# A new order of places in a software-pipelined DeltaNet stage, with N as one product and ln(beta) in the decay's exponent

## Chip, cores, metric

The program runs on the 8 cores of one Trainium2 chip, one launch for the whole layer. The time is device microseconds of the slowest core; a kernel's figure is the median of its runs. The profile shows one execution on its slowest core, here core 4.

## What is computed

One layer on 2048 tokens of 1024 features: a norm, one input projection, two groups of heads beside each other, an output projection, and an MLP. The change touches the second group, the gated DeltaNet (four heads of 128), and the places of the first group's index selection (the 256 best keys of a query) and rotary work. Cut to what matters:

```python
beta  = sigmoid(b)
g     = -exp(a_log) * softplus(a + dt_bias)
gc    = cumsum(g)                                   # within a chunk
decay = exp(where(incl, gc[:, None] - gc[None, :], -inf))
m     = where(strict, (k * beta) @ k.T * decay, 0)
u, w  = solve(m + eye, [v * beta, k * beta * exp(gc)])
# over the chunks, one after the other
v_new = u - w @ state
o     = (q * exp(gc)) @ state + (q @ k.T * decay) @ v_new
state = state * exp(g_last) + (k * exp(g_last - gc)).T @ v_new
```

## The kernel before

Each core owns 256 of the 2048 tokens. The sequence that a core sees is laid out so that its own tokens are the last two of 16 tiles of 128 tokens, and it computes the DeltaNet's state over all earlier tiles by itself. Three stages run one after the other: the input projection with the convolution, the gates and the index scores (to 391 us in the profile); `deltanet_and_selection`, which is stage 2 (391 to 771); and attention with the output projection and the MLP (771 to the end).

In stage 2 every engine walks the same list. A round r goes through the 20 places of `ROUND` in order; a place's name says what it does, and `LAG` says for which tile, t = r - lag. Nothing is reordered at run time: each engine takes its instructions in the order of the places and waits on semaphores. There are 16 tiles and 19 rounds, since the tail lags three rounds behind. The places, by letter:

- f0 to f6, front of tile t: the squares' sum (`ssk`), the transposition of v, the normed k (`kn`), the product kk = kn kn^T of four heads, the decay X = exp(-gb + gcum), N = kk * beta * X, N's transposition and its lower part LT. N goes to DRAM by SyncE (`f5`). For the own tiles the query's side comes with it (`qn`, `att`, its transposition).
- p0, q0, s1, s2, a triangular solve on GpSimd (POOL): the diagonal blocks of N, 16 by 16, are fetched from DRAM (`q0`), solved on POOL (`p0`, lines 1148 and on), turned on TensorE and ScalarE, stored, and fetched again as `Dinv` and `Y` (`s1`, `s2`).
- m0 to m4: the inverse of the whole tile is built from those blocks by doubling: E = LT Dinv and F, then Z1, E2, F2, Z2, E4, the transposition of kn (kT), and Z3.
- a0 to a3, the tail, the only part in which one tile waits for the one before: kS = kn state, r (line 1523, VectorE), vnew = Z r, and the state's update (line 1535); own tiles give their output too.

A product of four heads is eight TensorE instructions in one bank of PSUM (line 1196, `heads`), a transposition four (line 1203), and the copy out of a bank is one instruction of ScalarE (line 1343) or VectorE.

Two kinds of other work are put into the gaps of this list by `SidePlan`. The rotary work has six units in rounds 1 to 8: "load" (SyncE), "low", "cos" and "add" (VectorE), "sin" (POOL), "round" (ScalarE), and for the first two units "aq_out", a store of 1 MB to `aqT` by SyncE. Their places are given relative to names: "load" at m0, "low" and "cos" at a0, "add" at f4, "round" at s2, and "aq_out" as many places behind "low" as m0 has in the list (5, so place 6). The selection finds the threshold of the index scores bit by bit, 31 probes on ScalarE for one half of the queries and 31 on VectorE for the other, each a pass over some 2000 columns, three per round at the places of `PROBE_AT`, rounds 0 to 10. Behind them, at f4 of rounds 11 to 17, VectorE does the steps "fix", "value", "ties" and "bias".

The gates are made in stage 1 while the projection runs: ScalarE and VectorE pass `gcum`, `glast`, `beta` and the softplus between them, counted by the semaphores `gate_act` and `gate_dve`.

Of the kernel before, what the change touches and what calls it, by code (L numbers as in the profile page):

```python
# [5 lines left out]
fp32 = mybir.dt.float32  # L6
# [5 lines left out]
ALU = mybir.AluOpType  # L12
ACT = mybir.ActivationFunctionType

P = 128
# [6 lines left out]
B_HEADS, BD = 4, 128  # L22
# [11 lines left out]
R_W, R_B, R_A = 0, IDX_HEADS, IDX_HEADS + B_HEADS  # L34
# [155 lines left out]
def projection_and_scores(nc, S, OWN, a, projT, early, blocks):  # L190
# [4 lines left out]
    NT, NO, H = S // P, OWN // P, B_HEADS  # L195
# [4 lines left out]
    with ExitStack() as ctx:  # L200
# [11 lines left out]
        stage, conv_out = sb("stage", [P, SR, 512]), sb("conv_out", [P, CR, 512])  # L212
        sq = conv_out[:, :, :].rearrange("p (u k) s -> p u k s", u=2)
        ident, triu, score = [early[n] for n in "ident triu score".split()]
        gcum, beta, nbeg, etail, egl = [early[n] for n in "gcum beta nbeg etail egl".split()]
        zeros = score[:, 1, 0:B_HEADS * P]
        ikeys = sb("ikeys", [P, S], f32r)
        iq_hi, iq_lo = sb("iq_hi", [P, NO, IDX_HEADS, P], f32r), sb("iq_lo", [P, NO, IDX_HEADS, P], f32r)
# [91 lines left out]
        def _(sp):  # L310
# [28 lines left out]
            def side(s):  # L339
                for what, n in index.at("sp", s):  # L340
                    if what == "table":
                        if n >= 2:
                            users = [j for j, (kind, i, _, _) in enumerate(index.units) if i == n - 2 and kind == "ik" or n == 2 and kind == "iq"]
                            sp.wait_ge(by_sin, max(users) + 1)
                            sp.wait_ge(by_cos, max(users) + 1)
                        for k, name in enumerate(("cosT", "sinT")):
                            sp.dma_start(table[:, n % 2, k, :], a[name][:, cols(n)]).then_inc(table_in[n % 2], 16)
                    elif what == "values_out":
                        sp.wait_ge(v_low, n + 1)
                        sp.dma_start(blocks[4][:, plan.blocks[n]], vals[:, :, :, :].rearrange("p c g d -> p (c g d)").bitcast(fp32)).then_inc(v_out, 16)  # L350
                    elif what == "bar":
                        sp.dma_start(score[:, 0, :], a["bar"].to_broadcast([P, S])).then_inc(bar_in, 16)
                    else:
                        sp.wait_ge(gate_act, 7)
                        sp.dma_start(blocks[3].rearrange("t (h p) -> (t h) p", p=P), gates_T[:, :]).then_inc(gates_out, 16)

            n = RAW
# [70 lines left out]
        def _(dve):  # L428
# [60 lines left out]
            def gates(k):  # L489

                if k == 0:
                    dve.wait_ge(small_done, NB)
                    dve.wait_ge(const_in, 96)
                    gs.do(nc.vector.tensor_tensor(sp_a[:, :, :], sm[:, :, R_A:R_A + H], dtb[:, :].unsqueeze(1).to_broadcast([P, NT, H]), ALU.add))
                    gs.do(nc.vector.scalar_tensor_tensor(out=sp_b[:, :, :], in0=sp_a[:, :, :], scalar=-1.0, in1=sp_a[:, :, :],
                                                        op0=ALU.mult, op1=ALU.min))
                elif k == 1:
                    dve.wait_ge(gate_act, 4)
                    gs.do(nc.vector.scalar_tensor_tensor(out=sp_a[:, :, :], in0=sp_a[:, :, :], scalar=0.0, in1=sp_b[:, :, :],
                                                        op0=ALU.max, op1=ALU.add))  # L500
                    gs.do(nc.vector.scalar_tensor_tensor(out=gate[:, :, :], in0=sp_a[:, :, :], scalar=-1.0,
                                                        in1=alog[:, :].unsqueeze(1).to_broadcast([P, NT, H]), op0=ALU.mult, op1=ALU.mult))
                    gs.do(nc.vector.tensor_scalar(beta[:, :, :], beta[:, :, :], 1.0, None, ALU.add))
                    gs.do(nc.vector.reciprocal(beta[:, :, :], beta[:, :, :]))
                elif k == 2:
                    dve.wait_ge(gate_act, 6)
                    gs.do(nc.vector.tensor_tensor(etail[:, :, :], glast[:, :, :], gcum[:, :, :], ALU.subtract))
                else:
                    dve.wait_ge(gate_act, 8)
# [63 lines left out]
        def _(act):  # L573
# [89 lines left out]
            def gates(k):  # L663

                if k == 0:
                    ga.do(nc.scalar.activation(alog[:, :], alog[:, :], ACT.Exp))
                    ga.do(nc.scalar.activation(beta[:, :, :], sm[:, :, R_B:R_B + H], ACT.Exp, scale=-1.0))
                    act.wait_ge(gate_dve, 2)
                    ga.do(nc.scalar.activation(sp_b[:, :, :], sp_b[:, :, :], ACT.Exp))
                    ga.do(nc.scalar.activation(sp_b[:, :, :], sp_b[:, :, :], ACT.Ln, bias=one_col[:, :]))  # L670
                elif k == 1:
                    act.wait_ge(gate_pe, 1)
                    ga.do(nc.scalar.activation(flat(gcum), side_bank[:, 0:NT * H], ACT.Copy))
                    ga.do(nc.scalar.activation(flat(glast), side_bank[:, NT * H:2 * NT * H], ACT.Copy))
                else:
                    act.wait_ge(gate_pe, 2)
                    ga.do(nc.scalar.activation(gates_T[:, :], side_bank[0:NT * H, 2 * NT * H:2 * NT * H + P], ACT.Copy))
                    ga.do(nc.scalar.activation(egc[:, :, :], gcum[:, :, :], ACT.Exp))
                    ga.do(nc.scalar.activation(egl[:, :, :], glast[:, :, :], ACT.Exp))
                    act.wait_ge(gate_dve, 7)  # L680
                    ga.do(nc.scalar.activation(etail[:, :, :], etail[:, :, :], ACT.Exp))
# [59 lines left out]
        def _(pe):  # L741
# [32 lines left out]
            def side(s):  # L774
                for what, n in index.at("pe", s):
# [33 lines left out]
                                                    start=True, stop=True)  # L809
                        last.then_inc(turn_done, 1)  # L810
                    elif what == "gates" and n == 0:
                        pe.wait_ge(gate_dve, 4)
                        pe.wait_ge(v_low, NB)
                        nc.tensor.matmul(side_bank[:, 0:NT * H], triu[:, :], flat(gate), start=True, stop=True)
                        nc.tensor.matmul(side_bank[:, NT * H:2 * NT * H], ones[:, :], flat(gate), start=True, stop=True).then_inc(gate_pe, 1)
                    elif what == "gates":
                        pe.wait_ge(gate_act, 6)
                        nc.tensor.transpose(side_bank[0:NT * H, 2 * NT * H:2 * NT * H + P], flat(gcum), ident[:, :]).then_inc(gate_pe, 1)
                    else:
                        o, x, h = index.pieces[n]  # L820
# [2 lines left out]
                        if n < 3:  # L823
                            pe.wait_ge(small_done, NB)
                            pe.wait_ge(v_low, NB)
                            pe.wait_ge(gate_act, 7)
# [12 lines left out]
                side(u)  # L839


ROUND = "p0 a0 f0 a1 f1 m0 a2 f2 m1 f3 m2 a3 f4 f5 s1 m3 q0 m4 s2 f6".split()
STAGES = len(ROUND)
FRONT, MID, TAIL = range(3)
LAG = {"f": 0, "q": 0, "p": 1, "s": 1, "m": 2, "a": 3}
B16 = 16
NB16 = P // B16

# [1 line left out]
BLOCK_STEP = B16 * P + B16  # L850
HEAD_STEP = NB16 * BLOCK_STEP

PROBE_AT = {"act": ("f0", "f3", "m2"), "dve": ("a0", "m1", "f4")}
FAR = 1.0e30


# [86 lines left out]
def deltanet_and_selection(nc, S, OWN, topk, projT, consts, blocks, kept):  # L943
# [9 lines left out]
    with ExitStack() as ctx:  # L953
# [5 lines left out]
        gcum, beta, nbeg, etail, egl = [kept[n] for n in "gcum beta nbeg etail egl".split()]  # L959
# [68 lines left out]
        def run_rounds(steps, extra):  # L1028

            for r in range(NT + LAG["a"]):  # L1030
                for m, s in enumerate(ROUND):
                    t = r - LAG[s[0]]
                    if 0 <= t < NT:
                        steps(t, s)
                    extra(STAGES * r + m)
# [260 lines left out]
        def _(act):  # L1296
# [34 lines left out]
            def steps(t, s):  # L1331
# [37 lines left out]
                if s == "f3":  # L1369
                    po("X")  # L1370
                    for h in range(H):
                        last = nc.scalar.activation(T("X", t)[:, h, :], T("X", t)[:, h, :], ACT.Exp, scale=-1.0, bias=gcum[:, t, h:h + 1])
                    step(last)
                if s == "s1":
                    act.wait_ge(solved, t + 1)
# [31 lines left out]
        def _(dve):  # L1407
# [68 lines left out]
            def steps(t, s):  # L1476
# [14 lines left out]
                if s == "f4":  # L1491
                    pe("kk")
                    ac("D")
                    if t:
                        dve.wait_ge(n_out, 16 * t)
                    for h in range(H):
                        last = nc.vector.scalar_tensor_tensor(out=T("N", t)[:, h, :], in0=bank("kk")[:, h, :], scalar=beta[:, t, h:h + 1],
                                                              in1=T("X", t)[:, h, :], op0=ALU.mult, op1=ALU.mult)
                    step(last)
                    if is_own(t):  # L1500
                        pe("att")
# [509 lines left out]
def program(nc, S, OWN, a, projT, blocks, outT):  # L2011
    topk = min(TOPK_MAX, S // 4)
    with ExitStack() as ctx:
        early = {n: ctx.enter_context(nc.sbuf_tensor("e_" + n, [P, P], fp32)) for n in "ident triu upper_far off16".split()}
        early |= {n: ctx.enter_context(nc.sbuf_tensor("e_" + n, [P, S // P, B_HEADS], fp32)) for n in "gcum beta nbeg etail egl".split()}
# [102 lines left out]
```

## Time and profile before

| what | us |
|---|---|
| median of 3 runs | 1142.48 |
| lowest, highest run | 1141.49, 1199.59 |
| the profiled execution, its time | 1134.93 |
| the profiled execution, span on core 4 (slowest) | 1133.1 |
| spans of the 8 cores | 1114.9 to 1133.1 |
| mean granted clock of TensorE on the cores | 0.935 to 0.942 |
| TensorE busy in the span | 943.9 (83%) |
| VectorE, ScalarE, POOL busy | 698.3, 649.0, 458.0 |

The span runs from the first to the last instruction of a core. The median lies 7.5 us above the execution whose rows are shown. Busy shares are means over three stages with different limits; stage 2 has to be read by itself.

### The profile page before, as it was taken

How to read it: one execution, taken by the hardware profiler on the slowest of the kernel's cores; microseconds unless marked ns; L12 is line 12 of the kernel's file. 1: busy time of each engine (PE TensorE's matmuls, PEld its weight loads, DVE VectorE, ACT ScalarE, POOL GpSimd, SP SyncE). 2: the span in 40 equal slices, each digit the busy share in tenths (PEclk: the TensorE clock that was granted, in tenths of full speed). 3: DMA queues.
4: the chain of work that ended last, by engine and by line, in shares of the span. 5: the costliest groups of instructions: out<-in, count | busy, mean ns of one | idle time of the engine just before them, and what ended most of it. 6: DMA issues, size and time to landing. Idle time of an engine off the chain costs nothing. (4 is left out here: it accounts for less than half of the span.)

```text
span 1133.1 us, 17126 instructions; the slowest of 8 cores (1114.9 to 1133.1 us)
## 1 busy us (share of the span) xinstructions
PE 943.9 (83%) x5917; PEld 817.3 (72%) x5917; DVE 698.3 (62%) x1265; ACT 649.0 (57%) x1202; POOL 458.0 (40%) x645
## 2 busy tenths in 40 slices
PE   4979899999999746577878778665888889999996
PEld 3757678888888625566767667663666789999996
DVE  4667455657554585888886644644888545555543
ACT  5444346767666466688887445223766545455442
POOL 2220437567554346665655564300100033344440
PEclk9889989999999957998999989996999999999999
DMA  6727656563444346865524331205100144555551
GB/s 192 225 90 198 205 169 183 172 212 113 144 145 142 102 91 116 223 162 137 144 72 108 94 85 32 53 1 204 39 1 2 60 145 163 174 177 178 199 191 38
DMA packets 121445, 146.71 MB, mean 129 GB/s; under 512 B 32560, under 2 KB 86416, under 8 KB 120592
## 3 DMA queue, kind: packets, MB, share of 16 engines
q1 hardware_dynamic: 115024, 135.66, 42.0%
q10 hardware_dynamic: 6336, 9.96, 2.5%
q8 instruction: 48, 0.79, 0.3%
q14 instruction: 37, 0.30, 0.1%
HBM read 123.02 MB, written 22.58 MB: 128 GB/s over the span
## 5 line engine op out<-in xcount | busy, mean ns | idle before, releaser
L288 POOL TENSOR_TENSOR wl<-e_front,wh 128x1024 fp32r<-128x1024 f32 x53 | 129.7, 2448 | 204.8 <-ACT wh L605 204.6
L769 PE MATMUL ps<-xh,wh 128*128 128x512 f32 (+1 forms) x480 | 180.7, 377 | 18.8 <-DVE xl L303 13.2
L1635 POOL TENSOR_TENSOR m_wl<-m_raw,m_wh 128x1024 fp32r<-128x1024 f32 x38 | 91.9, 2418 | 247.7 <-ACT m_wh L1792 247.7
L771 PE MATMUL ps<-xh,wl 128*128 128x512 f32 (+1 forms) x480 | 176.7, 368 | 0.0
L770 PE MATMUL ps<-xl,wh 128*128 128x512 f32 (+1 forms) x480 | 176.7, 368 | 0.0
L769 PEld LDWEIGHTS ps<-xh,wh 128*128 128x128 f32 x480 | 92.9, 194 | 40.4 <-issue 16.6
L479 DVE SCALAR_TENSOR_TENSOR conv_out<-ps,cw,conv_out 128x511 f32<-128x511 f32 (+3 forms) x108 | 77.5, 718 | 69.7 <-ACT conv_out L625 67.0
L770 PEld LDWEIGHTS ps<-xl,wh 128*128 128x128 f32 x480 | 93.1, 194 | 14.3 <-issue 0.5
L771 PEld LDWEIGHTS ps<-xh,wl 128*128 128x128 f32 x480 | 92.7, 193 | 14.8
L1732 PE MATMUL m_ps<-m_ah,m_wh 128*128 128x256 f32 x320 | 93.9, 293 | 3.9 <-DVE m_al L1971 2.9
L1792 ACT ACTIVATE m_wh<-m_raw 128x1024 fp32r<-128x1024 f32 x72 | 75.6, 1050 | 35.0 <-DMA m_raw<-w_units 35.0
L1733 PE MATMUL m_ps<-m_al,m_wh 128*128 128x256 f32 x320 | 91.7, 286 | 0.0
L1734 PE MATMUL m_ps<-m_ah,m_wl 128*128 128x256 f32 x320 | 91.7, 286 | 0.0
L1732 PE MATMUL m_ps<-m_th,m_wh 128*128 128x256 f32 x256 | 72.6, 283 | 1.1 <-DVE m_tl L1978 1.1
L1152 POOL TENSOR_TENSOR g_prod<-g_sys,g_sol 32x14 f32<-32x14 f32 (+6 forms) x224 | 65.4, 292 | 17.6
L1432 DVE TENSOR_SCALAR_CACHE_REDUCE g_junk<-e_score,g_trial 128x2048 int8<-128x2048 f32 x31 | 72.4, 2336 | 0.0
L1733 PE MATMUL m_ps<-m_tl,m_wh 128*128 128x256 f32 x256 | 72.4, 283 | 0.0
L1734 PE MATMUL m_ps<-m_th,m_wl 128*128 128x256 f32 x256 | 72.4, 283 | 0.0
L1154 POOL TENSOR_TENSOR g_sol<-g_sol,g_prod 32x14 f32<-32x14 f32 (+6 forms) x224 | 63.6, 284 | 17.5
L1732 PEld LDWEIGHTS m_ps<-m_ah,m_wh 128*128 128x128 f32 x320 | 62.4, 195 | 5.8 <-issue 2.9
L605 ACT ACTIVATE wh<-e_front 128x1024 fp32r<-128x1024 f32 x54 | 56.8, 1056 | 14.4 <-ACT conv_out L641 10.1
L548 DVE SCALAR_TENSOR_TENSOR e_score<-ps,w_idx,e_score 128x512 f32<-128x512 f32 (+1 forms) x64 | 46.9, 733 | 27.4 <-ACT ps L709 21.8
(256 smaller groups left out, 2406.3 us busy)
## 6 DMA issues: line engine op xcount, KB each, us to landing
m_raw<-w_units SPq DMA_DIRECT2D x72, 512.0 KB, 3.9
e_front<-w_proj SPq DMA_DIRECT2D x54, 512.0 KB, 4.5
x_raw<-xT SPq DMA_DIRECT2D x32, 512.0 KB, 6.9
projT<-conv_out ACTq DMA_DIRECT2D x32, 256.0 KB, 3.9
e_front<-projT SPq DMA_DIRECT2D x32, 256.0 KB, 5.7
e_front<-gates_dram SPq DMA_DIRECT2D x16, 256.0 KB, 5.2
n_dram<-g_N SPq DMA_DIRECT2D x16, 256.0 KB, 2.4
g_Dinv<-dinv_dram SPq DMA_DIRECT2D x16, 256.0 KB, 3.0
```

What stands on the lines that cost most here:

```text
L288: engine.tensor_tensor(wl[:, n % WR], w_raw[:, n % RAW], wh[:, n % WR].bitcast(fp32), ALU.subtract).then_inc(done, 1)
L479: ins = nc.vector.scalar_tensor_tensor(out=out[:, skip:w], in0=acc[:, halo + skip - back:halo + w - back], scalar=cw[:, k, CONV - 1 - back ...
L769: nc.tensor.matmul(acc, high[:, k, :], part(xh), start=(k == 0), stop=False)
L770: nc.tensor.matmul(acc, high[:, k, :], part(xl), start=False, stop=False)
L771: last = nc.tensor.matmul(acc, low[:, k, :], part(xh), start=False, stop=(k == KC - 1))
L1152: st.do(nc.gpsimd.tensor_tensor(part, n[:, j + 1:, j:j + 1].to_broadcast(shape), sol[:, j:j + 1, 0:j].to_broadcast(shape), ALU.mult))
L1432: pick.do(nc.vector.tensor_scalar(low, s, own(trial).bitcast(fp32), None, ALU.is_ge, ALU.add, accum_out=own(count)))
L1635: engine.tensor_tensor(wl[:, n % RING, :], raw[:, n % RAW, :], wh[:, n % RING, :].bitcast(fp32), ALU.subtract).then_inc(done, 1)
L1732: nc.tensor.matmul(dst, hi, x_hi, start=first, stop=False)
L1733: nc.tensor.matmul(dst, hi, x_lo, start=False, stop=False)
L1734: return nc.tensor.matmul(dst, lo, x_hi, start=False, stop=last)
L1792: nc.scalar.activation(wh[:, n % RING, :], raw[:, n % RAW, :], ACT.Copy).then_inc(w_hi, 1)
```

## The change

Four things change.

1. `ROUND`, the order of the places. The tail no longer starts the round; m2 and m3 do, then the front's first products, then the tail with the later front places among it, and m0, s1, m1 close the round.
2. `LAG`: m2, m3 and m4 work on the tile three rounds back; m0 and m1 stay two back. So a tile's doubling is cut between two rounds, and the tail is in the round of m2 to m4.
3. `PROBE_AT` names other places. The places that `SidePlan` takes from names move with the list: "low" and "cos" stay at a0 (now place 5), "add" at f4 (11), "round" at s2 (19), "load" at m0 (now 13), "aq_out" 13 places behind "low" (now 18).
4. N of a tile that isn't own becomes one multiplication of 512 columns, kk times X, instead of four of 128 columns with beta as scalar; beta is put into X by the exponent's bias, ln(beta) + gcum instead of gcum. For that the gates make ln(beta) = min(b, 0) - ln(1 + exp(-|b|)) (`gln`) by one more operation of VectorE, and beta itself as exp(gln) in place of 1/(1 + exp(-b)). Own tiles keep N in four, since their att needs the decay without beta.

```diff
-ROUND = "p0 a0 f0 a1 f1 m0 a2 f2 m1 f3 m2 a3 f4 f5 s1 m3 q0 m4 s2 f6".split()
+ROUND = "p0 m2 f0 m3 f1 a0 m4 f2 a1 f3 a2 f4 a3 m0 f5 s1 q0 m1 f6 s2".split()
-LAG = {"f": 0, "q": 0, "p": 1, "s": 1, "m": 2, "a": 3}
+LAG = {"f": 0, "q": 0, "p": 1, "s": 1, "m": 3, "a": 3, "m0": 2, "m1": 2}
-PROBE_AT = {"act": ("f0", "f3", "m2"), "dve": ("a0", "m1", "f4")}
+PROBE_AT = {"act": ("f0", "f3", "m1"), "dve": ("m2", "a1", "f5")}
...
-                    t = r - LAG[s[0]]
+                    t = r - LAG.get(s, LAG[s[0]])
...
 # VectorE, the gates (sm[R_B] is b)
+                    raw_beta = sm[:, :, R_B:R_B + H]
+                    gs.do(nc.vector.scalar_tensor_tensor(out=gln[:, :, :], in0=raw_beta, scalar=-1.0, in1=raw_beta, op0=ALU.mult, op1=ALU.min))
...
-                    gs.do(nc.vector.tensor_scalar(beta[:, :, :], beta[:, :, :], 1.0, None, ALU.add))
-                    gs.do(nc.vector.reciprocal(beta[:, :, :], beta[:, :, :]))
+                    gs.do(nc.vector.scalar_tensor_tensor(out=gln[:, :, :], in0=sm[:, :, R_B:R_B + H], scalar=0.0, in1=gln[:, :, :],
+                                                        op0=ALU.min, op1=ALU.subtract))
...
+                    gs.do(nc.vector.tensor_tensor(gln[:, :, :], gln[:, :, :], gcum[:, :, :], ALU.add))
...
 # ScalarE, the gates
-                    ga.do(nc.scalar.activation(beta[:, :, :], sm[:, :, R_B:R_B + H], ACT.Exp, scale=-1.0))
-                    act.wait_ge(gate_dve, 2)
+                    act.wait_ge(gate_dve, 3)
+                    ga.do(nc.scalar.activation(gln[:, :, :], gln[:, :, :], ACT.Exp))
                     ga.do(nc.scalar.activation(sp_b[:, :, :], sp_b[:, :, :], ACT.Exp))
                     ga.do(nc.scalar.activation(sp_b[:, :, :], sp_b[:, :, :], ACT.Ln, bias=one_col[:, :]))
+                    ga.do(nc.scalar.activation(gln[:, :, :], gln[:, :, :], ACT.Ln, bias=one_col[:, :]))
...
                     ga.do(nc.scalar.activation(flat(glast), side_bank[:, NT * H:2 * NT * H], ACT.Copy))
+                    ga.do(nc.scalar.activation(beta[:, :, :], gln[:, :, :], ACT.Exp))
...
 # stage 2, ScalarE, place f3
-                        last = nc.scalar.activation(T("X", t)[:, h, :], T("X", t)[:, h, :], ACT.Exp, scale=-1.0, bias=gcum[:, t, h:h + 1])
+                        last = nc.scalar.activation(T("X", t)[:, h, :], T("X", t)[:, h, :], ACT.Exp, scale=-1.0,
+                                                    bias=(gcum if is_own(t) else gln)[:, t, h:h + 1])
...
 # stage 2, VectorE, place f4
-                    for h in range(H):
+                    for h in range(H if is_own(t) else 0):
                         last = nc.vector.scalar_tensor_tensor(out=T("N", t)[:, h, :], in0=bank("kk")[:, h, :], scalar=beta[:, t, h:h + 1],
                                                               in1=T("X", t)[:, h, :], op0=ALU.mult, op1=ALU.mult)
+                    if not is_own(t):
+                        last = nc.vector.tensor_tensor(T("N", t), bank("kk"), T("X", t), ALU.mult)
```

The counts that the gates' semaphores are waited for are raised by the added operations.

## Rows read from the trace of the kernel before

**Rows 1.** Windows on core 4: us, busy us per engine (instructions), granted clock, DMA share, GB/s.

```profile
391.00:450.80 59.80, 28.92 (x130) 22.14 (x130) 40.24 (x67) 37.61 (x76) 31.41 (x71) 0.63 0.52 95
450.80:559.70 108.90, 77.04 (x550) 68.84 (x550) 94.01 (x161) 87.92 (x178) 65.32 (x155) 0.94 0.67 165
559.70:616.20 56.50, 43.61 (x330) 39.17 (x330) 45.43 (x90) 49.05 (x103) 29.83 (x91) 0.97 0.36 90
616.20:633.00 16.80, 14.11 (x110) 12.56 (x110) 8.83 (x22) 9.08 (x22) 10.16 (x31) 1.00 0.41 105
616.20:771.00 154.80, 113.78 (x814) 100.85 (x814) 78.86 (x148) 64.13 (x146) 65.38 (x184) 0.93 0.22 57
162.30:190.00 27.70, 27.70 (x125) 22.85 (x125) 18.81 (x28) 19.59 (x32) 20.44 (x14) 1.00 0.51 145
```

**Rows 2.** Waits of stage 2, 391 to 771: total us, times, longest.

```profile
PE g_ps L1203 <- DVE g_N L1497: 33.4, 16, 3.1
...
PE g_ps L1196 <- DMA g_Y<-y_dram: 16.9, 6, 6.1
```

**Rows 3.** Timeline of round 11: start, duration; in brackets the wait before.

```profile
616.39 1.10 PE L1207 MATMUL g_ps<-g_sq,k_ones 128*128 128x512 f32 x2 [0.64 <-DVE g_LT L1506]
...
619.78 1.06 PE L1196 MATMUL g_ps<-g_LT,g_Dinv 128*128 128x128 f32 x8
...
620.68 1.06 PE L1196 MATMUL g_ps<-g_vnew,g_kt 128*128 128x128 f32 x8
...
621.77 1.12 DVE L1535 SCALAR_TENSOR_TENSOR g_state<-g_state,e_egl,g_ps 128x128 f32<-128x128 f32 x4 [4.49 <-PE g_ps L1196]
...
628.31 0.66 PE L1203 MATMUL g_ps<-e_ident,g_N 128*128 128x128 f32 x4 [1.82 <-DVE g_N L1497]
...
630.55 1.16 PE L1196 MATMUL g_ps<-g_Z,g_E 128*128 128x128 f32 x8 [0.25 <-ACT g_E L1343]
```

**Rows 4.** Groups by form on VectorE, 616 to 650: busy us, mean ns, idle.

```profile
L1497 DVE SCALAR_TENSOR_TENSOR g_N<-g_ps,e_beta,g_X 128x128 f32<-128x128 f32 x8 | 2.2, 343 | 0.0
...
L1506 DVE TENSOR_TENSOR g_LT<-g_ps,e_off 128x512 f32<-128x512 f32 x2 | 1.4, 682 | 0.0
```

**Rows 5.** Timeline: a probe on VectorE, a probe on ScalarE and its successor.

```profile
549.03 2.33 DVE L1432 TENSOR_SCALAR_CACHE_REDUCE g_junk<-e_score,g_trial 128x2048 int8<-128x2048 f32 x1
...
559.47 1.90 ACT L1308 ACTIVATE g_act_junk<-e_score,g_trial 128x1920 int8<-128x1920 f32 x1
...
562.16 0.60 ACT L1343 ACTIVATE g_vnew<-g_ps 128x512 f32<-128x512 f32 x1
```

**Rows 6.** Timeline of ScalarE where the gates are made.

```profile
177.40 1.28 ACT L678 ACT_TABLE_LOAD   x1
```

**Rows 7.** Timeline of VectorE in a round with the search for ties.

```profile
664.81 4.15 DVE L1449 TENSOR_TENSOR_SCAN g_rot<-k_bias 128x1920 f32<-128x1920 bf16 x1
...
671.25 0.69 DVE L1517 TENSOR_TENSOR g_Z<-g_Z,g_ps 128x512 f32<-128x512 f32 x1
```

**Rows 8.** Timeline of round 3: SyncE's issues, N, and ScalarE's rounding.

```profile
453.11 0.47 SPq L185 DMA_DIRECT2D g_rot<-projT  x1
...
458.62 1.49 SPq L1095 DMA_DIRECT2D aqT<-g_aq  x1
...
464.36 1.12 DVE L1497 SCALAR_TENSOR_TENSOR g_N<-g_ps,e_beta,g_X 128x128 f32<-128x128 f32 x4
...
470.99 1.06 ACT L1329 ACTIVATE g_aq<-g_rot 128x1024 fp32r<-128x1024 f32 x1 [0.97 <-DMA aqT<-g_aq]
```

**Rows 9.** Timeline of TensorE behind two gaps.

```profile
491.16 0.66 PE L1203 MATMUL g_ps<-e_ident,g_N 128*128 128x128 f32 x4 [2.74 <-DVE g_N L1497]
...
591.59 1.11 PE L1203 MATMUL g_ps<-e_ident,g_N 128*128 128x128 f32 x4 [3.07 <-DVE g_N L1497]
...
592.50 1.91 PE L1196 MATMUL g_ps<-g_E,g_F 128*128 128x128 f32 x8
```

**Rows 10.** Window on core 4, columns as in group 1.

```profile
592.50:594.20 1.70, 1.70 (x9) 1.70 (x9) 1.63 (x4) 1.07 (x3) 0.00 (x0) 0.50 0.71 170
```

More of the change, by code:

```diff
@@ L214, in projection_and_scores @@
         ident, triu, score = [early[n] for n in "ident triu score".split()]
-        gcum, beta, nbeg, etail, egl = [early[n] for n in "gcum beta nbeg etail egl".split()]
+        gcum, beta, nbeg, etail, egl, gln = [early[n] for n in "gcum beta nbeg etail egl gln".split()]
         zeros = score[:, 1, 0:B_HEADS * P]
@@ L353, in side @@
                     else:
-                        sp.wait_ge(gate_act, 7)
+                        sp.wait_ge(gate_act, 9)
                         sp.dma_start(blocks[3].rearrange("t (h p) -> (t h) p", p=P), gates_T[:, :]).then_inc(gates_out, 16)
@@ L496, in gates @@
                                                         op0=ALU.mult, op1=ALU.min))
+                    raw_beta = sm[:, :, R_B:R_B + H]
+                    gs.do(nc.vector.scalar_tensor_tensor(out=gln[:, :, :], in0=raw_beta, scalar=-1.0, in1=raw_beta, op0=ALU.mult, op1=ALU.min))
                 elif k == 1:
-                    dve.wait_ge(gate_act, 4)
+                    dve.wait_ge(gate_act, 5)
                     gs.do(nc.vector.scalar_tensor_tensor(out=sp_a[:, :, :], in0=sp_a[:, :, :], scalar=0.0, in1=sp_b[:, :, :],
@@ L502, in gates @@
                                                         in1=alog[:, :].unsqueeze(1).to_broadcast([P, NT, H]), op0=ALU.mult, op1=ALU.mult))
-                    gs.do(nc.vector.tensor_scalar(beta[:, :, :], beta[:, :, :], 1.0, None, ALU.add))
-                    gs.do(nc.vector.reciprocal(beta[:, :, :], beta[:, :, :]))
+                    gs.do(nc.vector.scalar_tensor_tensor(out=gln[:, :, :], in0=sm[:, :, R_B:R_B + H], scalar=0.0, in1=gln[:, :, :],
+                                                        op0=ALU.min, op1=ALU.subtract))
                 elif k == 2:
-                    dve.wait_ge(gate_act, 6)
+                    dve.wait_ge(gate_act, 8)
                     gs.do(nc.vector.tensor_tensor(etail[:, :, :], glast[:, :, :], gcum[:, :, :], ALU.subtract))
+                    gs.do(nc.vector.tensor_tensor(gln[:, :, :], gln[:, :, :], gcum[:, :, :], ALU.add))
                 else:
-                    dve.wait_ge(gate_act, 8)
+                    dve.wait_ge(gate_act, 10)
                     gs.do(nc.vector.scalar_tensor_tensor(out=nbeg[:, :, :], in0=beta[:, :, :], scalar=-1.0, in1=egc[:, :, :],
@@ L811, in side @@
                     elif what == "gates" and n == 0:
-                        pe.wait_ge(gate_dve, 4)
+                        pe.wait_ge(gate_dve, 5)
                         pe.wait_ge(v_low, NB)
@@ L816, in side @@
                     elif what == "gates":
-                        pe.wait_ge(gate_act, 6)
+                        pe.wait_ge(gate_act, 7)
                         nc.tensor.transpose(side_bank[0:NT * H, 2 * NT * H:2 * NT * H + P], flat(gcum), ident[:, :]).then_inc(gate_pe, 1)
@@ L825, in side @@
                             pe.wait_ge(v_low, NB)
-                            pe.wait_ge(gate_act, 7)
+                            pe.wait_ge(gate_act, 9)
                             pe.wait_ge(lowered, len(index.units))
@@ L958, in deltanet_and_selection @@
         gg, ln_qk = sb("gg", [P, 1]), sb("ln_qk", [P, 1])
-        gcum, beta, nbeg, etail, egl = [kept[n] for n in "gcum beta nbeg etail egl".split()]
+        gcum, beta, nbeg, etail, egl, gln = [kept[n] for n in "gcum beta nbeg etail egl gln".split()]
         rot, table = sb("rot", [P, 2, 2, 1024]), sb("table", [P, 2, 2, 1024])
@@ L2014, in program @@
         early = {n: ctx.enter_context(nc.sbuf_tensor("e_" + n, [P, P], fp32)) for n in "ident triu upper_far off16".split()}
-        early |= {n: ctx.enter_context(nc.sbuf_tensor("e_" + n, [P, S // P, B_HEADS], fp32)) for n in "gcum beta nbeg etail egl".split()}
+        early |= {n: ctx.enter_context(nc.sbuf_tensor("e_" + n, [P, S // P, B_HEADS], fp32)) for n in "gcum beta nbeg etail egl gln".split()}
         early["front"] = ctx.enter_context(nc.sbuf_tensor("e_front", [P, 6 * B_HEADS * P], fp32))
```

## The prediction, made before the changed kernel ran

> **What bounds the kernel now.** I read the windows first, cut where the state step r runs, because the change lies in one stage of three. The projection ahead of it keeps TensorE busy without a gap where the gates are made (27.7 of 27.7 us), and the stage in question, 391 to 771, does not: 28.9 of 59.8 us while it fills, 77.0 of 108.9 in the five rounds with rotary work, 43.6 of 56.5 in the next three [rows 1]. There ScalarE (49.1 of 56.5) is the fullest engine, with VectorE near it. In round 11, the first without probes, TensorE works 14.1 of 16.8 us: it is the bound there, with gaps. So the stage has three regimes, and a new order must be priced in each.
>
> The waits name the gaps. TensorE waits 33.4 us in 16 times for N, since the transposition of N stands between F2, Z2 and E4; and 16.9 us in six times for Y coming back from DRAM, the longest 6.1 [rows 2]. In round 11 the three gaps are 0.64 us for LT, 1.82 for N and 0.25 for the copy of E4 [rows 3].
>
> **The durations.** A product of four heads starts 0.90 us after the one before (619.78 to 620.68), and its reader starts 1.1 after it (620.68 to 621.77) [rows 3]. N takes 4 x 0.343 us, a VectorE operation of 512 columns 0.682, which occupies the engine some 0.6 of it [rows 4]. A probe holds ScalarE 2.69 us (559.47 to 562.16); one of VectorE lasts 2.33 [rows 5]. With these I follow the loop that closes on itself in each regime of the new order. These are estimates from rows.
>
> **The gates.** Sigmoid by logarithm adds one operation on VectorE and two on ScalarE, each some 0.3 us. Beta's exponential now comes with glast, a few places after a SiLU; before, an exponential in that position drew a table load of 1.28 us [rows 6], and the next SiLU another. So some 2.6 us more of ScalarE, and transposition, gate store and first score products wait on it by name. I take zero: TensorE has no gap for 27 us there [rows 1]. Without that cover it would cost 2.6; below zero nothing is in reach, as nothing gets shorter.
>
> **N as one product.** 1.37 - 0.68 = 0.7 us of duration, 0.45 of occupancy, in 14 rounds (the two own tiles keep four). Alone in the old order that would be up to 6 us, because N is waited for in each round. In the new order it hardly counts: the state product, E and F stand ahead of N's transposition, and TensorE reaches it 0.2 us before N.
>
> **Rounds without probes.** In the new order one tile's F2, Z2, E4, Z3 start a round and E, F, Z1, E2 of the next tile end it. The loop: F2 to its copy 1.1, copy 0.5, square 0.6, its sum 1.0, E4 0.9, kT and vT 0.5 each, kS to its reader 1.1, r 1.0, Z3's sum 0.7, then on TensorE without a gap vnew, kk, state, E, F at 0.9, N's transposition 0.7 with its wait, Z1 and E2 0.9 each: 14.9 against 16.8.
>
> Selection now lies between N and Z1's sum instead of between N and Z3's. The search for ties holds VectorE 6.4 us (664.81 to 671.25) [rows 7], the value step 5.2 by the same kinds. Z1's sum then comes late, Z2 waits for it, and the next round is 2.1 and 3.3 us longer. Own tiles add 5.3 (second norm product with its logarithm, qn, att, two more transpositions, N still in four).
>
> From r of round 11 to the end: what is left of that round behind r, 17.1 - 8.5 (by my loop r stands 8.5 into it, and the last probe makes it 17.1 instead of 14.9), then 14.9, 17.0, 23.5 and 20.8 for the own rounds, 15.3, 22.7 and 18.3 to drain. The sum is 141.1, against 154.8 in the window to 771, of which 0.7 lies behind the last operation: **-13**. Round 17 is long because a tile's Z2 must wait out the last ties and the own output is then in its chain; the extra lag of m2 to m4 gives that part nothing.
>
> **Rounds with probes, 8 to 10.** ScalarE closes the loop: copy E2 0.5, probe 2.7, copy F2 0.5, square 0.6, sum 1.0, E4 0.9, kT and vT 1.0, kS 1.1, r 1.0, Z3's sum 0.7, vnew 1.1, copy 0.5, X's exponential 1.2, probe 2.7, copy E 0.6, Z1 0.9, E2 1.1: 18.1. N is not in it. Round 8 has a rest of rotary work, 0.5. Three rounds 54.8 against 56.5: **-1.7**.
>
> **Rounds 3 to 7.** Here ScalarE has a rounding (0.95) after its third probe and VectorE has "low" and "cos" (1.25 and 1.15) behind r, and Z3's sum now stands right behind those, where before it was ahead of them. 18.1 + 3.35 = 21.4, times five 107 against 108.9: the gain of the Y wait (m0 now comes nine places later) is paid back by that sum.
>
> The moved steps carry DMAs. SP's load of rotary rows now waits for "low" at place 5 of the round and goes out some 6 us ahead of N's store, where it had 11 (issue 453.11, N 464.36); the next tile's "sin" on POOL and with it the solve come later, still ahead of the place where ScalarE needs the solution, by under 1 us. And the store aqT, issued four places behind the load before, is now behind q0, at place 18; ScalarE's rounding of the second unit waits for it at place 19. In the trace that rounding stood 0.97 us for a store issued at 458.62 and done at 470.99 [rows 8]. That one is a **new wait**: behind it on ScalarE are the copy of F2, the square and a probe, and behind those TensorE's E4. Bounds: 0 (landed) and 12.4 (row) less the 2.7 probe. I take the megabyte at the window's 165 GB/s [rows 1], 6.4, with 3.5 for SP's place behind N's landing, less the probe: 7.1, nearest to the row. Sum 114.1 against 108.9: **+5.2**.
>
> **Fill, 391 to 450.8.** The norm product of tile 2 already goes ahead; now its kk and N do too, instead of standing behind E of tile 0, which waits 6.1 us for Y [rows 2]. But a probe of ScalarE moves behind the solution's transposition, 2.7 us. 6.1 - 2.7 = 3.4; bounds 0 and -6.1; I take **-3**.
>
> **Allowance.** My loops run at full clock and without chance delays. Behind a gap of 3.07 us N's transposition took 1.11 instead of 0.66 and E4 1.91 instead of 1.06, 1.3 us together, at a granted clock of 0.50 [rows 9, 10]. The mean clock of the stage's parts (0.92 to 0.97) says that such falls stay; the old rounds contain them, mine don't. One in every fourth of 16 rounds: **+5**.
>
> Sum: 0 - 3 + 5.2 - 1.7 - 13 + 5 = -7.5 us. The span 1133.1 becomes 1125.6 and the profiled execution's 1134.9 becomes 1127.4. The median of the runs is 7.5 us above that execution, with the same program; the forecast is for the median, 1142.5 - 7.5 = **1135**. A measurement of this kernel can tell about 2%, 23 us, from no change.
>
> **Rivals.** *The stage takes the whole gain* (chance 0.25). aqT has landed in time, the fill gains all 6, the clock stays up: -6 - 1.9 - 1.7 - 13 = -22.6, so 1120. For it: six waits for Y and sixteen for N go [rows 2]. Against: ScalarE is already at 49 of 56 us [rows 1], and no order shortens that.
>
> *The clock falls in each probe round* (0.2). The new order lets TensorE stand 2.6 to 2.9 us between Z2 and the norm product, because the square on ScalarE is behind a probe. In the trace the clock went from 2.4 to 1.2 GHz behind a gap of 3.07, and behind one of 2.74 it did not [rows 9, 10]. Eight rounds at 1.3 us plus 3 for the rest, in place of the 5: +0.9, so 1143, no change. The Trainium skill, page "TensorE: Matmul & The Clock Gate", section "Why this matters for your kernels", advises against idle gaps between bursts of matmuls, because the array falls back to the half rate; by that rule this rival would be the forecast. The trace bears it out only in part.
>
> *Late loads stop the solve* (0.1), the end on the other side. With the load behind "low", the 2 MB of a unit land up to 4 us later than I think; "sin" blocks POOL, the solve ends behind ScalarE's place for it, and each us beyond 20 into the round counts whole. Rounds 4 to 6 at 4 us, and aqT at the row's 12.4: -7.5 + 12 + 5.3 = +9.8, so 1152, slower. It decides once the solve ends later than 20 us after F2; I have it at 19 to 20.7.
>
> *The forecast* has 0.4; 0.05 lies outside. Its own range is 1126 to 1144. The range of 8 in 10 reaches from 1115 to 1153. Faster by over 2% (under 1120) is something under half of the first rival and a bit of the outside, 0.17; slower by over 2% (above 1165) 0.05, since even the third rival stops short of it.
>
> **What would show it.** Right: rounds 11 to 13 at 15 to 17 us from r to r; probe rounds near 18.5; TensorE's waits for Y gone and those for N under 8 us; one wait of ScalarE for aqT of some 5 to 8 us; four fewer VectorE operations per N at 0.68; two more table loads near 167 us with TensorE still full. Wrong: probe rounds well under 18 (the loop through ScalarE is not what closes) or over 19.5 with a half clock; drain over 57 us from r of tile 13; a solve that ScalarE waits for.

## The result: 2.3% slower, and where the time is in the profile after

The changed kernel took 1166.4 us (median of 4 runs, 1161.5 to 1172.8) against 1142.0 for the one before: a ratio of 1.0233, with a 95% interval of 1.0161 to 1.0306. The ratio is that of the means, without the one run of the kernel before that was slow (1199.6 us). So the kernel is slower beyond the noise; whether by more than 2%, the runs leave open. The forecast was 1135, and the time lies above its own range (to 1144) and above the range of 8 in 10 (to 1153).

The profiled execution took 1167.6 us, with a span of 1165.8 on core 5. On cores 4 and 5 the third stage ran at a lower granted clock, 0.89, and took 377 and 379 us where the other cores took 360 to 363; on cores 2 and 3 the first stage did (0.91), and they reached stage 2 at 403 and 401 us, the others at 391 to 396. So stages are compared by the median of the eight cores. Stage 2 is cut by the starts of r on each core; it is counted from its first TensorE instruction (396.2 on core 4 before, behind the 391 of [rows 1]) to its last operation:

| stage 2, median of 8 cores, us | before | after | forecast of the difference | measured |
|---|---|---|---|---|
| fill, to tile 0's r | 52.5 | 53.9 | -3 | +1.4 |
| rounds 3 to 7, r to r | 105.0 | 126.8 | +5.2 | +21.8 |
| rounds 8 to 10 | 57.1 | 60.2 | -1.7 | +3.1 |
| r of round 11 to the end | 154.2 | 153.2 | -13 | -1.0 |
| clock falls, allowance | | | +5 | (within the rows above) |
| all of stage 2 | 368.2 | 394.8 | -7.5 | +26.6 |

Medians of parts do not add up to the median of the whole: the four rows give +25.3. Of the +21.8, 9.9 us lie in round 3 alone (19.2 to 29.1), the rest in rounds 4 to 7 (85.3 to 96.7 together). The other two stages are unchanged apart from the clock. First the windows of core 5, cut at the same places as [rows 1], and the one where the gates are made (columns as there):

```profile
391.10:443.40 52.30, 28.48 (x131) 21.20 (x132) 38.13 (x54) 38.25 (x78) 33.20 (x81) 0.65 0.65 130
443.40:572.00 128.60, 87.38 (x552) 78.42 (x551) 93.39 (x145) 88.02 (x179) 63.82 (x166) 0.83 0.55 139
572.00:633.50 61.50, 46.78 (x332) 42.36 (x331) 41.37 (x75) 46.83 (x99) 25.17 (x79) 0.92 0.39 75
633.50:648.50 15.00, 13.88 (x112) 12.70 (x112) 8.53 (x18) 8.58 (x23) 6.56 (x19) 1.00 0.45 95
633.50:786.50 153.00, 113.10 (x816) 101.06 (x815) 78.11 (x139) 63.01 (x145) 69.07 (x168) 0.92 0.24 52
160.00:190.00 30.00, 30.00 (x134) 24.79 (x133) 18.91 (x28) 22.97 (x38) 24.83 (x15) 1.00 0.54 176
```

The granted clock tells a part of it. In rounds 3 to 7 it is 0.83 on this core where it was 0.94 on core 4 [rows 1], in rounds 8 to 10 it is 0.92 against 0.97; core 4 had the highest of all in rounds 3 to 7 before, and the medians of the eight cores are 0.85 against 0.92 and 0.91 against 0.94. TensorE is busy 10 us longer in rounds 3 to 7 with as many matmuls. Round 11, at full clock, is 15.0 us long against 16.8 before: the new order is as fast there as forecast.

The waits of stage 2 on core 5 (total us, times, longest):

```profile
PE g_ps L1212 <- ACT g_sq L1358: 37.6, 12, 8.5
...
PE g_ps L1201 <- DVE g_Z L1525: 31.4, 16, 4.6
PE g_ps L1201 <- DVE g_Z L1517: 20.2, 10, 4.3
...
PE g_ps L1208 <- DVE g_N L1506: 4.8, 6, 2.3
...
ACT g_aq L1334 <- DMA aqT<-g_aq: 4.6, 1, 4.6
```

The waits of [rows 2] are all but gone: those for N fell from 33.4 us to 4.8, and none for Y is left. Three others head TensorE's list now, 89 us together: the norm product waits for the square, vnew for Z3's sum (L1525), Z2 for Z1's sum (L1517).

One round with rotary work, core 5, rounds 5 to 6 (start, duration; in brackets the wait before):

```profile
497.09 1.12 DVE L1531 SCALAR_TENSOR_TENSOR g_r<-g_ps,e_nbeg,g_vb 128x128 f32<-128x128 f32 x4 [5.73 <-ACT g_sq L1362]
...
498.24 1.55 DVE L1478 TENSOR_TENSOR k_keys<-g_rot,k_keys 64x1024 fp32r<-64x1024 f32 x1
...
499.82 1.23 DVE L1468 TENSOR_TENSOR g_rot<-g_rot,g_table 128x1024 f32<-128x1024 f32 x1
...
500.97 0.68 DVE L1525 TENSOR_TENSOR g_Z<-g_Z,g_ps 128x512 f32<-128x512 f32 x1
...
501.79 1.15 PE L1201 MATMUL g_ps<-g_r,g_Z 128*128 128x128 f32 x8 [3.90 <-DVE g_Z L1525]
...
502.76 1.90 PE L1201 MATMUL g_ps<-g_kn 128*128 128x128 f32 x8
...
514.18 1.13 PE L1201 MATMUL g_ps<-g_Z,g_E 128*128 128x128 f32 x8 [2.62 <-DVE g_Z L1517]
...
517.44 1.92 PE L1201 MATMUL g_ps<-g_E,g_F 128*128 128x128 f32 x8
...
521.51 1.13 DVE L1531 SCALAR_TENSOR_TENSOR g_r<-g_ps,e_nbeg,g_vb 128x128 f32<-128x128 f32 x4 [2.77 <-PE g_ps L1201]
```

"low" (L1478) and "cos" (L1468) stand between r and Z3's sum, so vnew waits 3.90 us; behind that wait the product kk takes 1.90 us, where [rows 3] has 1.06 for such a product. Behind the second gap, ahead of Z2, E4 takes 1.92, and the granted clock there is 0.50, which is 1.2 of 2.4 GHz:

```profile
517.40:519.50 2.10, 2.10 (x11) 2.06 (x10) 1.28 (x4) 1.04 (x5) 1.63 (x7) 0.50 0.69 210
```

So there are two falls in this round, and it is 24.4 us long.

### The profile page after: what moved, and what is told of

It is laid out like the page before. It is cut to its first block and busy times, and to the rows that moved or that the text cites. A ratio compares the mean times of both kernels' runs of the same rounds, so it can differ in the third digit from the quotient of the medians.

```text
span 1165.8 us, 17111 instructions; the slowest of 8 cores (1146.5 to 1165.8 us)
## 1 busy us (share of the span) xinstructions
PE 967.5 (83%) x5917; PEld 841.4 (72%) x5917; DVE 691.9 (59%) x1224; ACT 651.2 (56%) x1206; POOL 459.6 (39%) x645
## 5 line engine op out<-in xcount | busy, mean ns | idle before, releaser
L1740 PE MATMUL m_ps<-m_ah,m_wh 128*128 128x256 f32 x320 | 98.7, 308 | 3.7 <-DVE m_al L1979 2.7
L1741 PE MATMUL m_ps<-m_al,m_wh 128*128 128x256 f32 x320 | 96.2, 301 | 0.0
L1742 PE MATMUL m_ps<-m_ah,m_wl 128*128 128x256 f32 x320 | 96.2, 301 | 0.0
L1157 POOL TENSOR_TENSOR g_prod<-g_sys,g_sol 32x14 f32<-32x14 f32 (+6 forms) x224 | 71.8, 321 | 17.5
L1740 PE MATMUL m_ps<-m_th,m_wh 128*128 128x256 f32 x256 | 75.6, 295 | 1.1 <-DVE m_tl L1986 1.1
L1741 PE MATMUL m_ps<-m_tl,m_wh 128*128 128x256 f32 x256 | 75.5, 295 | 0.0
L1742 PE MATMUL m_ps<-m_th,m_wl 128*128 128x256 f32 x256 | 75.5, 295 | 0.0
L1740 PEld LDWEIGHTS m_ps<-m_ah,m_wh 128*128 128x128 f32 x320 | 68.4, 214 | 5.7 <-issue 3.0
L1741 PEld LDWEIGHTS m_ps<-m_al,m_wh 128*128 128x128 f32 x320 | 68.7, 215 | 0.2
L1742 PEld LDWEIGHTS m_ps<-m_ah,m_wl 128*128 128x128 f32 x320 | 68.6, 215 | 0.0
```

The costliest lines, as they stand in the source:

```text
L1157: st.do(nc.gpsimd.tensor_tensor(part, n[:, j + 1:, j:j + 1].to_broadcast(shape), sol[:, j:j + 1, 0:j].to_broadcast(shape), ALU.mult))
L1740: nc.tensor.matmul(dst, hi, x_hi, start=first, stop=False)
L1741: nc.tensor.matmul(dst, hi, x_lo, start=False, stop=False)
L1742: return nc.tensor.matmul(dst, lo, x_hi, start=False, stop=last)
```

## The experiments

All times of a kernel are beside runs of the kernel before on the same chip; the stage rows are medians of eight cores of one profiled execution, so they have no interval.

**The two halves of the change.** First N and the gates alone, in the old order; then the order alone.

```diff
 # n_only: the changed kernel with
+ROUND, LAG, PROBE_AT of the kernel before
 # order_only: the kernel before with
+ROUND, LAG, PROBE_AT of the changed kernel
```

> The order, lags and probe places of before, with only N as one product and ln(beta) in the gates. Theory A (N stands on the path of each round in the old order, where TensorE waited 33.4 us in 16 times for it): 14 rounds lose 0.45 to 0.7 us each, 5 to 9 us less than before, near 1135. Theory B (the wait for N ends when something else does, or the longer gates cost as much): within 3 us of before, 1142. If the added gate operations were on the path of the projection, up to 2.6 us more.

Measured: 1139.1 us, ratio 1.0003 (0.9948 to 1.0058), no difference that can be told. Stage 2 shows 364.1 us against 368.2, and the waits for N 24.0 us in 14 times where [rows 2] has 33.4 in 16:

```profile
PE g_ps L1208 <- DVE g_N L1506: 24.0, 14, 3.2
```

That is somewhat under what theory A asked, and B in the time: the shortening of N is seen in the wait, and some 4 us of it come out between two single executions.

> The new order, lags and probe places with the old N (four operations) and the old gates. Theory A (the order alone makes the kernel slower, and N hardly counts in it): 1163 to 1170, rounds 3 to 7 at 24 to 25 us from r to r. Theory B (the gates or the new N cost): near 1142, with rounds 3 to 7 near 21.

Measured: 1159.4 us, ratio 1.0222 (1.0134 to 1.0310); rounds 3 to 7 together 127.4 us, stage 2 397.1. The time lies a little under theory A's band, but beside the runs of its own chip the ratio is the changed kernel's. Theory A: the order makes all of the loss. Stage 2 is 2.3 us longer than with the new N, a difference that two single executions don't tell from none.

**The rotary steps.** "low" and "cos" moved from a0 to m3.

```diff
-            low = b + STAGES + at("a0")
+            low = b + STAGES + at("m3")
-            self.put("dve", b + at("a0"), "cos", i)
+            self.put("dve", b + at("m3"), "cos", i)
-                self.put("sp", low + at("m0"), "aq_out", i)
+                self.put("sp", b + STAGES + at("a0") + at("m0"), "aq_out", i)
```

> The changed kernel, but VectorE's low and cos of a rotary unit stand at m3, ahead of r, where VectorE idles 2.7 us, and no more between r and Z3's sum; the store of aqT keeps its place. Theory A (these two steps make Z3's sum, and with it vnew, late, and the gap of 3.7 us ahead of vnew lets the clock fall): the gap goes to 1.0, rounds 4 to 7 go from 24.2 to 21 or 22, 10 to 14 us less than the changed kernel, about 1154. Theory B (ScalarE's loop or the late sum of Z1 closes the round anyway): 24 us stays, less than 3 us in all.

Measured: 1142.0 us, ratio 1.0056 (1.0017 to 1.0094). By the ratios that is some 20 us under the changed kernel, more than theory A asked. Rounds 4 to 7 went from 96.7 us to 85.6 together, 21.4 each; stage 2 from 394.8 to 376.2. On core 4 the wait of vnew is the 1.0 us of rounds without rotary work, and the one gap left, ahead of the norm product, still brings the half clock:

```profile
510.58 2.08 PE L1212 MATMUL g_ps<-g_sq,k_ones 128*128 128x512 f32 x2 [3.14 <-ACT g_sq L1358]
517.87 1.13 PE L1201 MATMUL g_ps<-g_r,g_Z 128*128 128x128 f32 x8 [1.01 <-DVE g_Z L1525]
```

**The clock.** Idle products of two constants keep TensorE at work in its gaps.

```diff
+            def fill(n):
+                for k in range(n * H):
+                    nc.tensor.matmul(fill_ps[:, k % H, :], ident[:, :], off16[:, :], start=True, stop=True)
                 if s == "f0":
+                    if 2 <= t <= 10:
+                        fill(2)
                     ac("sq")
 # and fill(3) at a1 ahead of the wait for r, fill(2) at m2 ahead of the wait for E2, tiles 0 to 5
```

> The changed kernel with idle products of constants on TensorE (into a bank that nothing reads) in its three gaps: 2 x 0.9 us ahead of the norm product in rounds 2 to 10, 2.7 us ahead of vnew and 1.8 us ahead of Z2 in the rounds with rotary work. Theory A (the gaps let the clock fall, and the slow products behind them are on the path): E4 takes 1.06 instead of 1.9 us, rounds 8 to 10 go from 20.1 to 18.7, rounds 3 to 7 from 24.2 to 22.5, 10 to 14 us less than the changed kernel. Theory B (the slow products lie beside a longer chain, or the clock does not follow the gaps): rounds unchanged within 0.3 us, or longer by what the idle products add.

Measured: 1154.9 us, ratio 1.0190 (1.0069 to 1.0312). The time alone does not tell this from the changed kernel; the stage does. Stage 2 lost 14.0 us, 394.8 to 380.8, and is shorter on each core than on any core of the changed kernel: rounds 4 to 7 went from 24.2 us each to 21.8, rounds 8 to 10 from 60.2 to 56.5 at a granted clock of 1.00 where it was 0.91. Theory A. What is left over the kernel before is mostly round 3, 30.9 us, whose gap ahead of the norm product (7.05 us on core 4) the filling does not close. This also splits the price of the two rotary steps: at full clock rounds 4 to 7 take 21.8 us each with the steps at a0, and 20.7 with them at m3 and the filling at f0 (below). That puts the steps' own time on the path at some 1.1 of the 2.8 us a round, an estimate, and the rest at the fall that they bring. On core 4 the products behind the filled gaps run at full clock:

```profile
519.28 1.12 PE L1217 MATMUL g_ps<-g_sq,k_ones 128*128 128x512 f32 x2
...
520.24 1.05 PE L1202 MATMUL g_ps<-g_E,g_F 128*128 128x128 f32 x8
...
619.35 1.12 PE L1217 MATMUL g_ps<-g_sq,k_ones 128*128 128x512 f32 x2 [2.75 <-ACT g_sq L1369]
620.31 1.05 PE L1202 MATMUL g_ps<-g_E,g_F 128*128 128x128 f32 x8
```

The last two rows are of round 11, which has no filling any more. There the clock happened to hold through a gap of 2.75 us, and that round was as short as the filled ones.

**The store aqT**, put one place behind "low" in the kernel with the rotary steps at m3.

```diff
-                self.put("sp", b + STAGES + at("a0") + at("m0"), "aq_out", i)
+                self.put("sp", b + STAGES + at("f1"), "aq_out", i)
```

> The run with low and cos at m3, and the store aqT issued at f1, one place behind them, no more 13 places later behind q0. Theory A (ScalarE's rounding of the second unit waits for that store, which SyncE issues late): the round from tile 0's r to tile 1's goes from 26.2 us to 21, and nothing else moves: 5 us less than the run with low and cos at m3. Theory B (the store is slow because of what else the DMA engines move): the wait stays, 24 us or more in that round.

Measured: 1142.6 us, ratio 1.0057 (0.9977 to 1.0138), so not to be told in the time; round 3 went from 26.2 us to 20.9, and is 20.6 in the next kernel, which keeps the edit. Theory A for that round: 5.3 us, in the one round in which ScalarE's rounding waited for the store. But something else moved too: rounds 4 to 7 took 87.7 us together where they took 85.6, and ScalarE waits 1.8 to 3.9 us for a solve in them on each core, where it waited 0.2 at most. In the changed kernel the wait for the store stands on core 5 as:

```profile
458.20 0.48 SPq L1100 DMA_DIRECT2D aqT<-g_aq  x1
...
464.28 1.06 ACT L1334 ACTIVATE g_aq<-g_rot 128x1024 fp32r<-128x1024 f32 x1 [4.63 <-DMA aqT<-g_aq]
...
466.39 2.08 PE L1212 MATMUL g_ps<-g_sq,k_ones 128*128 128x512 f32 x2 [4.81 <-ACT g_sq L1358]
```

**Both repairs and the filling of the gap that is left.**

```diff
 # m3_aq, and at f0 only:
+                    if 2 <= t <= 10:
+                        fill(2)
```

> As m3_aq, with 2 x 0.9 us of idle products ahead of the norm product in rounds 2 to 10 (the only gap of more than 2 us that is left in them). Theory A (the clock falls behind that gap and E4 and the transpositions behind it are on the path): rounds 8 to 10 go from 58.4 us together to 55, the rounds of 21 us to 19.5, some 8 to 10 us less than m3_aq, below the kernel before. Theory B (without rotary work in its way the loop through VectorE closes the rotary rounds): rounds 8 to 10 gain as before, 3 to 4 us, the rotary rounds nothing.

Measured: 1140.0 us, ratio 0.9994 (0.9899 to 1.0090); against the kernel with only the rotary steps moved, rounds 4 to 7 went from 85.6 to 82.7 us and rounds 8 to 10 from 58.4 to 56.8, not to the 55 of theory A; stage 2 is 364.0. The filling ends with round 10, so the gap that stands ahead of round 11's r is not filled; in the last run below, where it is, rounds 8 to 10 take 55.2. The rotary rounds gain as theory A has it, at 20.7 us each not quite its 19.5; the time comes level with the kernel before, not below it. With these gaps closed ScalarE waits for the solve in rounds 3 to 7, on each core three or four times, 4.1 to 10.6 us in all; in the changed kernel it does not wait for it there. Two windows of core 1 show the clock's price nearly by itself, the first a round with a filled gap, the second the next one, without:

```profile
561.30:579.70 18.40, 15.73 (x129) 14.54 (x128) 14.78 (x27) 16.40 (x36) 9.92 (x32) 1.00 0.37 93
579.70:599.80 20.10, 15.64 (x112) 13.76 (x111) 11.80 (x23) 14.49 (x33) 11.25 (x37) 0.92 0.33 84
```

The second has less work on TensorE, VectorE and ScalarE and takes 1.7 us more; its clock is 0.92.

**SyncE's order in the rounds without probes.**

```diff
-ROUND = "... a3 m0 f5 s1 q0 m1 f6 s2".split()
+ROUND = "... a3 m0 f5 q0 s1 m1 f6 s2".split()
```

> As m3_aq_fill, with q0 ahead of s1 in the list, so that SyncE fetches the next tile's blocks without first waiting for the solve of the tile ahead. Theory A (in the rounds without probes the loop solve 10 us, store and fetch 6 us on POOL and SyncE is the bound, 16 to 17 us): from r of round 11 to the stage's end 153 us becomes 143 to 148. Theory B (something else, the selection's end or the own tiles' chains, is late there): 152 to 154 as in all runs so far.

Measured: 1138.0 us, ratio 1.0010 (0.9907 to 1.0113); from r of round 11 to the end 150.1 us against 152.2, and rounds 3 to 7 together 107.6 against 103.3. Theory A falls: it asked for 143 to 148, so the fetch behind the solve is not what holds that part.

**The ties.**

```diff
                 elif what == "ties":
+                    return
```

> The changed kernel without the two VectorE operations of the search for ties (4.2 and 2.2 us, twice); the rule for equal scores is left out. Theory A (while VectorE's scan runs, POOL's solve stands still, 16 us instead of 10, and the next tile waits): the solve of tile 12 takes 10 to 11 us and the round from tile 10's r to tile 11's goes from 25.7 us to under 20; 11 us less in the two rounds with ties together. Theory B (only the 6.4 us of VectorE in front of Z1's sum count): the solve stays over 13 us, 2 to 5 us less.

Measured (one execution, without an interval): from r of round 11 to the end 142.0 us against 153.2, 11.2 less. The two rounds with ties went from 25.7 us to 19.7 and from 19.6 to 12.6, and others grew a little; over the whole part each search costs 5.6 us of the 6.4 that VectorE spends on it. The number is theory A's, the mechanism is not. On core 5 of the changed kernel the solve does stand still beside the scan:

```profile
672.45 4.20 POOL L1157 TENSOR_TENSOR g_prod<-g_sys,g_sol 32x36 f32<-32x36 f32 x1
672.47 4.15 DVE L1455 TENSOR_TENSOR_SCAN g_rot<-k_bias 128x1920 f32<-128x1920 bf16 x1
...
676.73 2.25 POOL L1159 TENSOR_TENSOR g_sol<-g_sol,g_prod 32x36 f32<-32x36 f32 x1
...
678.90 0.69 DVE L1517 TENSOR_TENSOR g_Z<-g_Y,g_ps 128x512 f32<-128x512 f32 x1
...
680.20 0.63 ACT L1384 ACTIVATE g_solT<-g_sol 32x256 f32<-32x256 f32 x1 [6.99 <-POOL g_sol L1159]
...
681.36 1.01 PE L1201 MATMUL g_ps<-g_Z,g_E 128*128 128x128 f32 x3 [5.42 <-ACT g_E L1348]
```

but on cores 0 to 3 the scan missed the solve, which took 11.4 us or less there, and the round with the ties and the one ahead of it were 43.5 to 44.8 us together, against 41.7 to 45.1 on cores 4 to 7, where the solve took over 16. So the stop of POOL is worth little here; the 6.4 us ahead of Z1's sum count nearly whole.

**The selection's end in single passes**, at places where VectorE idles, once in the old order and once in the new one.

```diff
-        free = [slot for slot in range(last + 1, self.slots) if slot % STAGES == at("f4")]
-        for i, (what, o) in enumerate([("fix", 0), ("value", 0), ("ties", 0), ("bias", 0), ("value", 1), ("ties", 1), ("bias", 1)]):
-            self.put("dve", free[i], what, o)
+        # value becomes va, vb, vc (one pass each), ties becomes scan, over
+        for r, place, *whats in plan:
+            for what, o in whats:
+                self.put("dve", STAGES * r + at(place), what, o)
 # plan: the list of places, left out here
 # old order: a0 and m1 of rounds 11 to 16; new order: m2 and f2 of rounds 11 to 17
 # new order: the filling at f0 to round 11
```

> The old order with the new N (as n_only), and the selection's end cut into single passes that stand where VectorE idles in the rounds without probes: behind r (4.4 us idle) and behind Z1's sum (2.4 us idle), no more between N and Z3's sum. Theory A (each us of that end at f4 is paid in full, since the next sums wait behind it): from r of round 11 to the stage's end 152.8 us becomes 138 to 145, 8 to 14 us less than n_only, 1 per cent under the kernel before. Theory B (POOL's solve or the own tiles' chain is as late): 150 or more, no difference that can be measured.

Measured: 1122.8 us, ratio 0.9891 (0.9858 to 0.9923); from r of round 11 to the end 146.7 us against 152.8 in n_only.

> As m3_aq_fill, with the selection's end cut into single passes at m2 and f2 of rounds 12 to 17 (ahead of r, 3.1 us idle, and behind kn, 2.5 us idle), where it stood at f4, ahead of Z1's sum. Theory A (that place made the new order lose what it gains in rounds without probes): from r of round 11 to the end 152 us becomes 138 to 145, and the kernel is 1 to 2 per cent under the one before. Theory B (solve and own tiles bound that part): 150 or more.

Measured: 1123.2 us, ratio 0.9912 (0.9876 to 0.9949); the same part 146.5 us against 152.2. Both beat both kernels, by about 1% the one before, and they are equal: with the selection's end spread, the new order with its repairs and filling is no faster than the old one. Of the 8 to 14 us of theory A about 6 came, since some of the passes now delay something else, as the traces show. In the old order the scan at a0 meets the solve on each core, and ScalarE waits 5.9 to 6.3 us for it. In the new one the round from tile 11's r to tile 12's took 25.8 us, where it took 20.9 without the spreading: an own tile's step on VectorE waits there for POOL on core 4, TensorE waits for that step (1.75 to 3.59 us on the eight cores), and the product behind the gap is slow:

```profile
661.84 0.69 DVE L1523 TENSOR_TENSOR g_table<-g_ps,g_table 128x512 f32<-128x512 f32 x1 [3.17 <-POOL g_table L1176]
...
662.59 1.12 PE L1215 MATMUL g_ps<-e_ident,g_table 128*128 128x128 f32 x4 [3.20 <-DVE g_table L1523]
...
663.50 1.92 PE L1204 MATMUL g_ps<-g_Y,g_E 128*128 128x128 f32 x8
```

What these two would be worth was not tried.

## Why the prediction was wrong, step by step

**The clock: the step that failed first is the allowance.** It put a fall of the clock in "one in every fourth of 16 rounds: +5", and the loops beside it ran at full clock. With the gaps filled, those loops were nearly right: two probe rounds took 18.3 and 18.5 us where 18.1 was forecast, rotary rounds 21.8 where 21.4 was. But unfilled, the clock fell in each probe round on all eight cores (0.91 or 0.92 as the round's mean) and in most rotary rounds (down to 0.79), and they took 20.0 and 24.2. The filling took 14.0 us out of stage 2, where the allowance had 5. That is the rival of the clock, and its mechanism is shown; its own sum was too small, since it counted eight rounds with one fall, where the rotary rounds have two, and kept the gain of 13 us. The rule of the Trainium skill that stands beside that rival (page "TensorE: Matmul & The Clock Gate", section "Why this matters for your kernels": no long idle gaps between bursts of matmuls) points the same way. It is made for gaps somewhat longer than those of 2.5 to 2.7 us here, so it did not by itself make that rival the forecast; the measurement goes further, with products behind such gaps at 1.90 us and behind filled ones at 1.05. The row in which one gap of 2.74 us had done no harm [rows 9] was given too much weight.

**Rounds 3 to 7** (+5.2 forecast, +21.8 measured). The loop saw "low" and "cos" ahead of Z3's sum and gave them 2.4 us, 21.4 in all, so 107 against 108.9. It did not look at what TensorE does meanwhile: nothing, for 3.9 us, which is the second fall. Moving the two steps took 18.6 us out of stage 2. The new wait for aqT was foreseen, forecast at 7.1 us, and its repair was worth 5.3 in that round. These gains overlap: the two repairs and the filling of the last gap together took 30.8 us out of stage 2.

**Rounds without probes** (-13 forecast, -1.0 measured). Round 11 took 15.0 us for a forecast of 14.9. What was mis-sized is, for a part at least, the selection's end, "the next round is 2.1 and 3.3 us longer": without the ties alone the part is 142.0 us long, close to the 141.1 that the forecast had with them. The loop gave Z2 some 3 us of slack for a late Z1's sum. On the eight cores Z2 waits 2.6 to 4.0 us behind the value step and 3.8 to 5.7 behind the first search, where the forecast has 2.1 and 3.3, and taking a search out saves 5.6. The loop also ran at full clock, and that part's is 0.92. How the 12 us divide between these was not tried.

**Fill** (-3 forecast, +1.4 measured). Y's wait went, and N of tile 2 came 10.8 us earlier after the stage's start (443.07 - 396.2 before, 427.18 - 391.1 after), but tile 0's r did not, on the median. The cores' fills lie between 47.6 and 55.3 us before and between 52.3 and 56.5 after, so a difference of 1.4 is not told from none. ScalarE waits for the first two solves there on each core, 3.2 to 7.2 and 1.8 to 4.0 us, where before it waited once, 3.1 at most: the forecast's own sign of being wrong, "a solve that ScalarE waits for". Whether that took the gain was not tried.

**Rounds 8 to 10** (-1.7 forecast, +3.1 measured): the clock, as above. **N** is waited for as little as forecast (4.8 us). **The gates** cost nothing, as forecast: TensorE is busy 30.00 of 30.00 us there, around the added table load:

```profile
160.75 1.28 ACT L679 ACT_TABLE_LOAD   x1
162.04 0.26 ACT L679 ACTIVATE e_beta<-e_gln 128x64 f32<-128x64 f32 x1
```

**The rival of the late loads** did not come in rounds 4 to 6: ScalarE waits for a solve in the fill and in the rounds with the selection's end, not there. It was covered, not absent: with the gaps of the changed kernel closed (the kernel with both repairs and the filling), ScalarE does wait for the solve in those rounds. Whether the loads make it late was not tried.

## What to carry to other kernels

When a loop is laid out anew on paper, write down for the matrix engine not only when its next product starts but how long it stood idle ahead of it; a gap of 2.5 us that costs nothing by itself cost some 1.7 us in the products behind it here, once per round. Work that is "put into the gaps" of another engine belongs at a place where that engine idles, and not right ahead of an operation that others wait for: two steps of 2.8 us together, moved by two places, were worth 18.6 us here. And a change that removes the waits which the profile names as the longest has gained nothing until the new order has been searched for the waits that take their place.

## What the runs showed of the hardware

While VectorE ran its scan (two operands in SBUF, 4.15 us), one small operation of POOL that takes 0.2 to 0.3 us in most places took 4.20 and ended 0.03 us behind the scan, and the next stood 2.25 beside VectorE's 2.22. In the old order with the selection's end spread, each scan has such an operation beside it on all eight cores, of 3.95 to 4.48 us. The Trainium skill, page "SBUF — State Buffer", section "SBUF: two separate sides", says that the two engines share a pair of ports which one instruction holds whole; the rows agree.

The fall of the clock does not follow each gap: behind 2.66 us in one run the norm product took 2.08, behind 2.75 in another 1.12. Whether it falls can't be read from the length of a gap alone.
